# W_o loaded through ACT's DMA queue in one request; another order of head 0's banks, the table turn and the first weight splits

## The diff under test

SyncE no longer loads W_o; ScalarE requests it whole in head 14, after chunk 6. Chunk c of the scores goes to bank `s_bank(c)` instead of `2 + c % 4`, and head 0 waits for the copies of V ahead of chunk 2 instead of chunk 0. The rotation table is turned ahead of the last latent tile's transposes instead of behind them. The first query and key weights are split on ScalarE ahead of the last tile's squares and on GpSimd ahead of the key rotation.

```diff
@@ -503,13 +503,7 @@
                         sp.dma_start(qT_hi[np_][QH:QH + 1, t * P:(t + 1) * P].bitcast(F32).rearrange("o (p c) -> o p c", c=1),
                                      nm[:, t:t + 1].bitcast(F32)).then_inc(row_out[half], 16)
 
-            def load_wo(ks, here):
-
-                for k in ks if here else ():
-                    sp.wait_ge(vh_out, H)
-                    sp.dma_start(wo_sb[:, k, :], w_o[0, k * P:(k + 1) * P, :]).then_inc(ld_wo, 16)
-
-            def head(h, first, odd_next, wq_left, wk_left, pair, nxt=True, wo=False):
+            def head(h, first, odd_next, wq_left, wk_left, pair, nxt=True):
                 if wq_left:
                     sp.wait_ge(wq_rest, h + 2)
                     load_wq(h * QH + 2 * QH)
@@ -520,12 +514,9 @@
                     spread(h - 1, 1)
                 if nxt:
                     max_row(h + 1, 1 if odd_next else 0, 0)
-                load_wo((0, 1, 2), wo)
                 spread(h, 0)
-                load_wo((3, 4, 5), wo)
                 if nxt:
                     max_row(h + 1, 1 if odd_next else 0, 1)
-                load_wo((6, 7), wo)
 
             max_row(0, 0, 0)
             max_row(0, 0, 1)
@@ -537,7 +528,7 @@
             sp.wait_ge(qp_done, 2 * H)
             sp.dma_start(Ga, ln_g[0, 0:1, :].broadcast_to([P, D])).then_inc(ld_ln, 16)
             sp.dma_start(Ba, ln_b[0, 0:1, :].broadcast_to([P, D])).then_inc(ld_ln, 16)
-            head(H - 2, False, True, False, False, 7, True, True)
+            head(H - 2, False, True, False, False, 7)
             head(H - 1, False, False, False, False, 7, False)
 
             for t in range(T):
@@ -746,13 +737,16 @@
                 if c in (0, 4):
                     pe.wait_ge(q_rest, h * 2 + (1 + half))
                     pe.wait_ge(row_out[half], h * 64 + 64)
-                at = PS[:, 2 + c % 4, 0:w]
+                if isinstance(h, int) and h == 0 and c == 2:
+                    pe.wait_ge(vA_out, 7)
+                    pe.wait_ge(vD_out, 7)
+                at = PS[:, s_bank(c), 0:w]
                 ks, qs = slice(j * P, (j + 1) * P), slice(q0, q0 + w)
                 mm(at, kT_hi[hp][0:QH + 1, ks], qT_hi[hp][0:QH + 1, qs], True, False)
                 mm(at, kT_hi[hp][0:QH, ks], qT_lo[hp][0:QH, qs], False, False)
                 ins = mm(at, kT_lo[hp][0:QH, ks], qT_hi[hp][0:QH, qs], False, not diag)
                 if diag:
-                    ins = mm(PS[:, 2 + c % 4, 0:P], causal_bf[:], ident_bf[:], False, True)
+                    ins = mm(PS[:, s_bank(c), 0:P], causal_bf[:], ident_bf[:], False, True)
                 ins.then_inc(s_done, 1)
 
             def values(h, hp, c):
@@ -804,14 +798,13 @@
                     elif not first:
                         values(h - 1, np_, CHUNKS - 2 + c)
 
-            zn_tile(T - 1)
-
             pe.wait_ge(trig_done, 1)
             pe.wait_ge(z_out, T)
             for half in range(2):
                 for t in range(4):
                     ins = nc.tensor.transpose(PS[0:2 * ROPE, 2 + half, t * P:(t + 1) * P], turn_tab[:, half * 4 + t, :], ident[:])
             ins.then_inc(tab_turned, 1)
+            zn_tile(T - 1)
             pe.wait_ge(wq_rest, 1)
             pe.wait_ge(znT_out, T)
             pe.wait_ge(zlo_out, T)
@@ -834,8 +827,6 @@
                         pe.wait_ge(krT_out, 2)
                     rough(0, 0, i, 0)
                     i += 1
-            pe.wait_ge(vA_out, 7)
-            pe.wait_ge(vD_out, 7)
             pe.wait_ge(krT_lo, 2)
             pe.wait_ge(ones_out, 1)
             head(0, 0, True, True, None)
@@ -1010,8 +1001,20 @@
                 ins = nc.scalar.activation(turn_tab[:, :, at0:at0 + HR], angle[:], ACT.Sin, scale=sign)
             ins.then_inc(trig_done, 1)
             act.wait_ge(ld_small, 16 * 6)
+
+            def split_wq(n):
+                act.wait_ge(ld_wq, n * 48 + 48)
+                nc.scalar.activation(wq_hi[:], wq_raw, ACT.Copy).then_inc(wq_split, 1)
+
+            def split_wk(p):
+                act.wait_ge(ld_wk, p * 32 + 32)
+                nc.scalar.activation(wk_hi[:], wk_raw, ACT.Copy).then_inc(wk_split, 1)
+
             for t in range(T):
 
+                if t == T - 1:
+                    split_wq(0)
+                    split_wk(0)
                 act.wait_ge(z_out, t + 1)
                 nc.scalar.activation(sq_junk, zs[t % 2][:, 0:QL], ACT.Square, scale=QL ** -0.5, accum_out=ms[:, t, 0:1]).then_inc(ms_done, 1)
                 act.wait_ge(ms_done, 2 * t + 1)
@@ -1028,14 +1031,6 @@
                     ins = nc.scalar.activation(dst, src, ACT.Copy, scale=gw)
                 ins.then_inc(znT_out, 1)
 
-            def split_wq(n):
-                act.wait_ge(ld_wq, n * 48 + 48)
-                nc.scalar.activation(wq_hi[:], wq_raw, ACT.Copy).then_inc(wq_split, 1)
-
-            def split_wk(p):
-                act.wait_ge(ld_wk, p * 32 + 32)
-                nc.scalar.activation(wk_hi[:], wk_raw, ACT.Copy).then_inc(wk_split, 1)
-
             def q_hi(n, np_, half):
                 cols = slice(half * 512, (half + 1) * 512)
                 act.wait_ge(q_roped, n * 2 + (half + 1))
@@ -1070,7 +1065,7 @@
                 act.wait_ge(s_done, h * CHUNKS + (c + 1))
                 if not (isinstance(h, int) and h == 0 and c < 4):
                     act.wait_ge(pv_done, h * CHUNKS + (c - 3))
-                nc.scalar.activation(probs[c % 4][:, 0:w], PS[:, 2 + c % 4, 0:w], ACT.Exp).then_inc(exp_done, 1)
+                nc.scalar.activation(probs[c % 4][:, 0:w], PS[:, s_bank(c), 0:w], ACT.Exp).then_inc(exp_done, 1)
 
             def head(h, hp, first, nxt, pair, wq_left, wk_left, pair_next):
                 n, np_ = h + 1, 1 - hp
@@ -1089,6 +1084,9 @@
                             if not first:
                                 act.wait_ge(pv_done, h * CHUNKS)
                             v_head(n, np_)
+                        if c == 6 and isinstance(h, int) and h == H - 2:
+                            act.wait_ge(vh_out, H)
+                            act.dma_start(wo_sb, w_o[0].rearrange("(k p) n -> p k n", p=P)).then_inc(ld_wo, 16)
                         if c == 7 and wq_left:
                             act.wait_ge(qp_done, n * 2 + 2)
                             act.wait_ge(ld_wq, n * 48 + 96)
@@ -1097,7 +1095,7 @@
                             split_wk(pair_next)
                     else:
                         if c == 3:
-                            act.wait_ge(ld_wo, 16 * KD)
+                            act.wait_ge(ld_wo, 16)
                             act.wait_ge(lo_out, 2 * H)
                             act.wait_ge(q_rest, 2 * H)
                         if 3 <= c < 11:
@@ -1107,8 +1105,6 @@
                     if c == 6:
                         o_copy(h, 0)
 
-            split_wq(0)
-            split_wk(0)
             act.wait_ge(z_done, T)
             act.wait_ge(ld_wv, 32)
             nc.scalar.activation(wv_hi[:], wv_raw, ACT.Copy).then_inc(wv_split, 1)
@@ -1770,6 +1766,16 @@
             pool.sem_inc(consts, 1)
 
 
+            def wq_parts(n):
+                pool.wait_ge(wq_split, n + 1)
+                g_.tensor_tensor(wq_lo[:], wq_raw, wq_hi[:].bitcast(F32), ALU.subtract).then_inc(wq_rest, 1)
+
+            def wk_parts(p):
+                pool.wait_ge(wk_split, p + 1)
+                g_.tensor_tensor(wk_lo[:], wk_raw, wk_hi[:].bitcast(F32), ALU.subtract).then_inc(wk_rest, 1)
+
+            wq_parts(0)
+            wk_parts(0)
             pool.wait_ge(trig_done, 1)
             pool.wait_ge(z_out, T)
             x1, x2 = k_rope[:, :, 0:HR], k_rope[:, :, HR:ROPE]
@@ -1782,14 +1788,6 @@
                 ins = g_.tensor_tensor(k_rot[:, :, at0 + HR:at0 + ROPE], rope_k[:, 2], rope_k[:, 3], ALU.add)
             ins.then_inc(krot_done, 1)
 
-
-            def wq_parts(n):
-                pool.wait_ge(wq_split, n + 1)
-                g_.tensor_tensor(wq_lo[:], wq_raw, wq_hi[:].bitcast(F32), ALU.subtract).then_inc(wq_rest, 1)
-
-            def wk_parts(p):
-                pool.wait_ge(wk_split, p + 1)
-                g_.tensor_tensor(wk_lo[:], wk_raw, wk_hi[:].bitcast(F32), ALU.subtract).then_inc(wk_rest, 1)
 
             def q_parts(n, np_, last, count):
 
@@ -1806,9 +1804,7 @@
                     g_.tensor_tensor(qT_lo[np_][0:QH, cols], qT_full[np_][0:QH, cols], qT_hi[np_][0:QH, cols].bitcast(F32),
                                      ALU.subtract).then_inc(q_rest, 1)
 
-            wq_parts(0)
-            wk_parts(0)
-            q_parts(0, 0, wk_rest, 1)
+            q_parts(0, 0, krot_done, 1)
             wq_parts(1)
             q_parts(1, 1, wq_rest, 2)
             wq_parts(2)
@@ -1914,6 +1910,11 @@
     return half, j, q0, (half + 1) * 512 - q0, j >= half * 4
 
 
+def s_bank(c):
+
+    return (4, 5, 2, 3)[c % 4]
+
+
 def v_bank(g):
 
     return (2, 3, 6, 7)[g % 4]
```

## The computation

```python
z = h @ w_in
q_lat = _rms_norm(z[..., :Q_LORA], q_norm_g)
kv_lat = _rms_norm(z[..., Q_LORA:Q_LORA + KV_LORA], kv_norm_g)
k_rope = _apply_rope(z[..., Q_LORA + KV_LORA:], cos, sin)
q = (q_lat @ w_uq).reshape(B, S, MLA_HEADS, QK_NOPE + QK_ROPE)
kv = (kv_lat @ w_ukv).reshape(B, S, MLA_HEADS, QK_NOPE + V_HEAD)
...
s = s.astype(jnp.float32) * scale
s = jnp.where(key_pos[None, :] <= q_pos[:, None], s, -jnp.inf)
p = jax.nn.softmax(s, axis=-1).astype(v.dtype)
return jnp.einsum('bhqk,bkhd->bqhd', p, v)
...
return o @ w_o
```

## Baseline

| what | value |
|---|---|
| time, median of 3 runs | 1146.67 us (1145.92 to 1148.86) |
| time of the profiled execution | 1148.63 us |
| its span in the trace | 1146.7 us |
| TensorE (PE) busy | 1027.3 us, 90% |
| VectorE (DVE) busy | 749.3 us, 65% |
| ScalarE (ACT) busy | 434.2 us, 38% |
| chain that ended last: PE, DVE, issue, DMA | 79%, 12%, 3%, 3% |
| DMA moved | 187.12 MB, first slice 346 GB/s |

### Its profile

How to read it: one execution, slowest core, us unless ns; L and a number is a source line. 1 busy time by engine, 2 the same in 40 slices (tenths; PEclk the granted TensorE clock), 3 DMA queues, 4 the chain that set the end, 5 groups by cost and what they waited for, 6 DMA issues and landing times.

```text
span 1146.7 us, 15378 instructions
## 1 busy us (share of the span) xinstructions
PE 1027.3 (90%) x4526; PEld 708.9 (62%) x4527; DVE 749.3 (65%) x1005; ACT 434.2 (38%) x693; POOL 339.2 (30%) x305
## 2 busy tenths in 40 slices
PE   0999899999999999999699983899999999999971
PEld 0766566666666666665378862677777777777530
DVE  8289554555555554554478888777777777777538
ACT  0332433444333443333411102455545555554302
POOL 1000213233222432322323442233333333333227
PEclk9999899999999999999899995899999999999976
DMA  9977000111111111113412236599888977698473
GB/s 346 342 258 231 7 9 16 22 17 26 17 22 24 24 21 17 25 17 102 136 49 74 74 132 248 217 337 349 328 324 311 372 273 269 223 345 335 136 304 146
DMA packets 100565, 187.12 MB, mean 163 GB/s; under 512 B 70322, under 2 KB 70322, under 8 KB 85170
## 3 DMA queue, kind: packets, MB, share of 16 engines
q1 hardware_dynamic: 89876, 169.90, 43.1%
q0 software_dynamic: 10656, 16.80, 4.3%
HBM read 181.21 MB, written 27.33 MB: 182 GB/s over the span
## 4 chain that ended last, share of the span: by engine, by line
PE 79%; DVE 12%; issue 3%; DMA 3%; ACT 2%; SPq 1%; DVEq 0%; POOL 0%; ACTq 0%; POOLq 0%
PE banks L619 74%; PE banks L930 3%; DVE reg_mod L1268 2%; DVE kT_lo L1349 2%; PE banks L629 1%; PE banks L947 1%; DMA qT_hi<-nm 1%; DMA reg_x<-y_rows 1%; PE banks L877 1%; DVE reg_h L1370 1%; DMA reg_mod<-in_b_mod_dram 1%; DVE reg_x L1717 0%; DVE reg_up L1712 0%; DVE bn L1713 0%; PE banks L661 0%
## 5 line engine op out<-in xcount | busy, mean ns | idle before, releaser
L1656 DVE TENSOR_TENSOR wgu_lo<-gu_ring,wgu_hi 128x2048 fp32r<-128x2048 f32 x72 | 164.5, 2286 | 90.0 <-ACT wgu_hi L1209 88.7
L1209 ACT ACTIVATE wgu_hi<-gu_ring 128x2048 fp32r x70 | 134.0, 1915 | 131.2 <-PE banks L619 127.4
L1073 ACT ACTIVATE reg_work<-banks 128x512 f32<-128x512 f32 x192 | 93.3, 488 | 224.2 <-PE banks L619 223.7
L619 PE MATMUL banks<-reg_work 128*65 128x512 f32 (+3 forms) x384 | 155.4, 487 | 0.0
L1359 DVE TENSOR_REDUCE nm<-banks 128x1 fp32r<-128x128 f32 (+7 forms) x128 | 96.1, 756 | 80.9 <-PE banks L619 79.3
L619 PE MATMUL banks<-qT_hi,kT_hi 97*128 97x512 f32 x192 | 121.3, 632 | 12.4 <-DMA qT_hi<-nm 10.7
L619 PE MATMUL banks<-reg_x,reg_work 128*128 x288 | 129.6, 593 | 1.7 <-DVE reg_work L1667 1.7
L619 PE MATMUL banks<-wgu_hi,xgT_hi 128*128 128x512 f32 x288 | 116.7, 405 | 2.8 <-DVE xgT_lo L1646 2.8
L619 PE MATMUL banks<-wgu_hi,xgT_lo 128*128 128x512 f32 x288 | 113.5, 394 | 0.0
L619 PE MATMUL banks<-wgu_lo,xgT_hi 128*128 128x512 f32 x288 | 112.6, 391 | 0.0
L619 PEld LDWEIGHTS banks<-reg_x,reg_work 128*128 128x128 f32 x288 | 52.0, 190 | 53.6 <-issue 53.6
(11 more groups left out here) (311 smaller groups left out, 2019.1 us busy)
## 6 DMA issues: line engine op xcount, KB each, us to landing
gu_ring<-in_w_gate_dram SPq DMA_DIRECT2D x32, 1024.0 KB, 6.6
gu_ring<-in_w_up_dram SPq DMA_DIRECT2D x32, 1024.0 KB, 9.2
reg_x<-in_w_down_dram SPq DMA_DIRECT2D x32, 1024.0 KB, 9.9
reg_up<-in_w_mod_dram SPq DMA_DIRECT2D x16, 1024.0 KB, 6.8
reg_x<-in_x_dram SPq DMA_DIRECT2D x2, 2048.0 KB, 14.1
reg_klo<-in_w_mod_dram SPq DMA_DIRECT2D x4, 1024.0 KB, 6.3
reg_work<-in_w_mod_dram SPq DMA_DIRECT2D x4, 1024.0 KB, 5.1
reg_work<-inv_rows SPq DMA_DIRECT2D x32, 128.0 KB, 3.8
```

Of the source, the lines that this page charges most:

```text
L619: return nc.tensor.matmul(o, a, b, start=start, stop=stop, skip_group_check=True)
L1073: nc.scalar.activation(probs[c % 4][:, 0:w], PS[:, 2 + c % 4, 0:w], ACT.Exp).then_inc(exp_done, 1)
L1209: nc.scalar.activation(wgu_hi[half][:], raw[:, :, half * 4:half * 4 + 4, :], ACT.Copy).then_inc(gu_hi, 1)
L1656: dve_.tensor_tensor(wgu_lo[half][:], raw[:, :, half * 4:half * 4 + 4, :], wgu_hi[half][:].bitcast(F32), ALU.subtract).then_inc(gu_lo, 1)
```

## On the chip

The edit hardly moved the run time (-0.32%).

The changed kernel takes 1144.38 us (median of 13 runs, 1142.03 to 1146.51) against 1146.67 us; the ratio of the runs is 0.9968, 95% interval 0.9956 to 0.9980. It is faster, by 3.7 us by the ratio (2.3 us by the medians), where 10.7 us were predicted.

A forecast was written before the change was run, and what follows sets the result against it. Bound at the end of the heads by small transfers on SyncE's queue, elsewhere near the change by TensorE. Sum: 1146.7 - 8 - 0.5 - 3.1 + 0.9 = 1136 us; predicted 1136.0, range 1132.0 to 1141.5.

The forecast's parts named there:

- somewhat: End of the heads: W_o's 4 MB slow the small transfers a little, so TensorE resumes near 545.5 us instead of 553.49.
- 8 and 0.5 of clock: End of the heads: 8 us off the path by moving W_o, plus 0.5 us of clock lost after the long stand.
- the 2.2 us: Head 0's 3.1 us of stand and clock, against 0.9 us for the later first query projection.
- way to no gain: W_o's load holds up every small transfer, lands only after 556 us, the stand returns: 1148 us; within 0.3% 0.05, slower 0.02.
- The term of 8 us: Ahead of head 15's chunk 4: TensorE resumes near 545.5 us instead of 553.49 once W_o leaves SyncE's queue.
- its half microsecond: Behind the long stand at the end of the heads: under 1 us of lost clock regained, 0.5 in the sum.
- The step at head 0: Head 0 starts without waiting for the copies of V: 1.65 us, plus up to 1.7 us of clock.
- The term of 1.65 us: Ahead of head 0: the stand for the copies of V goes, 1.65 us.
- the late splits: Two splits, 0.55 and 0.44 us, ahead of the last tile's squares: the first query projection starts 0.9 us later.
- the sum's 3.1: Head 0: 3.1 us off the forecast time, for the 1.65 us stand and the clock behind it.

The follow-up runs named there:

- early parts alone: The changed kernel with W_o loaded by SyncE in eight requests as before, banks, table turn and first splits kept: 1147.36 us against 1146.9 us, ratio 1.0012.

## Looking back

### Why the prediction was wrong

**The direction and the place were right.** W_o did leave SyncE's queue, the stand of 10.72 us ahead of head 15's chunk 4 went, and the kernel is faster: 1144.38 us against 1146.67, ratio 0.9968. But 1136 us were predicted, and 1144.38 lies above the range of 1132 to 1141.5.

**The main cause: W_o's 4 MB hold up the small transfers from another queue too.** The prediction took the wait to be one of queue order, and let the 4 MB slow the small transfers "somewhat", so that TensorE resumes near 545.5 us, at head 15's chunk 4. This step failed: it resumed at 550.16. Leaving the queue did work, as head 14's sums were asked for 3.8 us sooner (531.51 against 535.27 us) where 1.6 were predicted. But while W_o is in flight the two queues take turns packet by packet on the same DMA engines (187 packets of 4 KB beside 189 of 4 bytes from 537 to 539 us), so each of SyncE's tiny packets goes with a big one. The row of maxima for head 15's chunk 0, requested from 528.94 us on, was there for TensorE at 543.09 only, behind a stand of 3.83 us that the kernel before did not have (537.99 us). Behind that stand the granted clock was 0.50 (1.2 GHz; 543 to 547 us), where the same chunks had run at 1.00 before. The sums, behind that row in the queue, took 11.9 us instead of 5.1, and the row for chunk 4 left behind them at 545.60; it landed 0.41 us after TensorE was through with the chunks ahead.

With only a quarter of W_o loaded and all else the same, chunk 0 started at 537.27 us without a stand, chunk 4 at 542.38, and the first product with W_o 7.8 us earlier (562.06 against 569.86). These 7.8 us are what the other 3 MB cost at the end of the heads; how much of them would be left at the kernel's end that run cannot show, as its experts work on other data. In time, moving W_o alone gained 3.8 us by the ratio (0.9967, 1143.3 against 1146.9 us) where the sum had 8.5 for it (8 and 0.5 of clock). These 4.7 us are most of the miss: 10.7 us were predicted and 3.7 measured by the ratio, 7.0 fewer. Most of the rest is the 2.2 us that the early parts did not give, below.

The prediction's own way to no gain, a load that holds up every small transfer, named this mechanism, but tied it to a load that lands only after 556 us. W_o landed at 543.25 and held them up all the same.

The Trainium skill, page "DMA: Bandwidth & Descriptors", section "Queues, rings and completion order", says that each DMA engine goes round its queues at the granularity of packets. The traces agree that the queues take turns: 187 to 189 with 4 KB packets, 283 to 283 with 2 KB ones.

**Where W_o lands was nearly right, how long it takes was not.** It was to be requested at 527.6 us, take 12 us at the rate of the first slice, and land near 542. It was requested at 526.25, took 17.0, and landed at 543.25; ScalarE split it at 549.31 without waiting for it. That the landing is only 1.3 us off is in part luck: the load took 5 us longer, but started 1.3 us sooner, and 527.6 and 12 leave 2.4 us of room to 542. The mistake that counted was to hold the load against ScalarE's need alone, and to leave what runs beside it at "somewhat".

**The term of 8 us measured 3.3 us, the clock behind it more than its half microsecond.** Chunk 4 starts 3.3 us earlier, of which 0.9 us were there in head 14 already (the copy of head 15's V, 525.60 against 526.46 us). From there to the first product with W_o another 1.6 us are gained (4.95 - 3.33): before, chunk 4 ran behind the long stand at a granted clock of 0.50 (553 to 556 us), in the changed kernel at 1.00 (550 to 556 us). The lower clock now falls on the chunks ahead of chunk 4, where it was not counted. The whole change has the ratio 0.9968 and W_o's move alone 0.9967, so that move is all of the measured gain.

**The step at head 0 failed.** The prediction took the bracket in the profile, 1.65 us released by VectorE's copy of V, and let the new banks remove it. With the new banks the stand is 1.50 us, and the releaser named is another copy of VectorE, the key rest `kT_lo`. The kernel before did not wait for V's last copy either: it asks for seven of the eight copies of each engine (`vA_out, 7` and `vD_out, 7`). VectorE's seventh ends at 165.10 us, the copy of the key rest at 169.86, 0.2 us ahead of head 0 (kernel before):

```profile
164.41 0.69 DVE L1439 COPY reg_x<-banks 128x512 f32<-128x512 f32 x1 [1.69 <-PE banks L619]
...
169.17 0.69 DVE L1444 CAST kT_lo<-kT_lo 32x1024 fp32r<-32x1024 f32 x1
```

So the wait on the key rest came last in the kernel before too. With that copy moved six groups of V earlier in the changed kernel, the stand vanished and head 0 started at 168.95 us instead of 170.66. The term of 1.65 us was worth nothing.

**The clock behind head 0 came, and the late splits cost what was said.** The granted clock from 171 to 175 us went from 0.57 to 1.00, and the lead (before minus after) from -0.6 us at head 0's start to +0.9 by head 14, about the 1.45 us that the sum's 3.1 had for it besides the stand. The first query projection starts 9.8 us behind the transposes of the tile before the last (122.97 to 132.77 us) instead of 9.0 (123.16 to 132.18): 0.8 us lost where 0.9 were predicted. Still, with these early parts alone the kernel took 1147.36 against 1146.9 us, ratio 1.0012 (1.0003 to 1.0022): no gain where 2.2 us were predicted. The profiled run of these early parts has a lead of 1.9 us at chunk 4 of head 15, where the long stand (9.55 us) is still there, and 0.5 us at the first product with W_o (574.35 against 574.81 us): behind that stand the granted clock is 0.50 from 553 to 557 us. In the experts nothing is left (731.44 against 731.23). Whether the timed runs lose it in the same places is open.

**What stays open.** In the profiled run of the changed kernel the lead falls from 4.2 to 2.6 us between the experts' first two turns, with a granted clock of 0.57 from 728 to 732 us; with W_o alone moved the clock is 1.00 from 726 to 738 us and the lead stays at 4.4. Each is one profiled run; whether the timed runs lose this too, and why the clock fell there, was not seen.

### What to carry to other kernels

Moving a large load to another engine's queue freed the issuing order here, not the DMA engines: the chain of small transfers beside it still paid, link by link, and the row of 512 maxima, in packets of 4 bytes, went with one packet of W_o for each of its own. Requesting the load in eight spaced pieces gave no more (ratio 0.9980 against 0.9968): it was in flight for longer, to 546.09 us, and met the next link of the chain. So look for a stretch in which no small transfer is on the critical path, or shrink the chain itself, before counting the stand as gained; neither was tried here. Where a wait is for several things, a bracket names one, and it can name the wrong one; look up in the kernel which count each wait asks for, and what else ends within a microsecond, before a change removes only that one.

### What the runs showed of the hardware

- A request on SyncE's queue made 2.1 us after ScalarE's 4 MB request did not move at once: the broadcast of 528.39 us had no packet from 530 to 533 us, while W_o moved 243.
- While W_o kept the DMA engines busy, the two hardware queues shared them one for one by packets: 189 against 187 with 4 bytes beside 4 KB, 283 against 283 with 4 bytes beside 2 KB, and in single windows of 0.17 us 16 against 15 to 18 against 18. Halving the large packets gave the small ones 1.5 times the rate. With W_o in eight spaced requests it was not so: 453 of SyncE's packets beside 154 of W_o's from 534 to 536 us.
- TensorE's granted clock fell behind the stand ahead of head 0 in the kernel before (1.65 us; 0.57 from 171 to 175 us) and with W_o alone moved (1.66 us; 0.51 from 171 to 174 us), and stayed at 1.00 behind a stand of 1.50 us in the changed kernel and with the early parts alone. Behind the stand of 3.83 us ahead of head 15's chunk 0 it was 0.50 (543 to 547 us).
